# Modulation chunks, router logits and expert slots rearranged around the second norm of a two-layer trunk

## The chip, the cores and the metric

The kernel runs on one core of a Trainium2 chip. TensorE is called PE here, VectorE DVE, ScalarE ACT, GpSimd POOL; SP is the engine that issues most loads. The metric is the device time of one execution in microseconds (us), lower is better. All arithmetic is on 32-bit numbers; a large product is split into a high and a low part of each operand and done in three passes.

## The reference, cut to what matters

```python
for layer in range(DEPTH):                                   # DEPTH = 2
    sh1c, sc1c, g1c, sh2c, sc2c, g2c = modulation(c_ctx[None], w_mod[layer], b_mod[layer])
    sh1l, sc1l, g1l, sh2l, sc2l, g2l = modulation(c, w_mod[layer], b_mod[layer])
...
    xc = xc + g1c * oc                                       # oc, ol: attention and gating, projected out
    xl = xl + g1l * ol
    hc = rms_norm(xc, norm2[layer]) * (1 + sc2c) + sh2c      # the router's norm
    hl = rms_norm(xl, norm2[layer]) * (1 + sc2l) + sh2l
    xc = xc + g2c * ec_moe(hc, moe_router[layer], moe_w_gate[layer], moe_w_up[layer], moe_w_down[layer])
    xl = xl + g2l * ec_moe(hl, moe_router[layer], moe_w_gate[layer], moe_w_up[layer], moe_w_down[layer])

def modulation(cvec, w_mod, b_mod):
    m = jax.nn.silu(cvec) @ w_mod + b_mod                    # (1, 1024) by (1024, 6144), a layer
    return [p[:, None, :] for p in jnp.split(m, 6, axis=-1)]

def ec_moe(x, w_router, w_gate, w_up, w_down):               # 16 experts, each picks its own tokens
    logits = jnp.einsum('btd,de->bet', x, w_router, preferred_element_type=jnp.float32)
    aff = jax.nn.softmax(logits, axis=1)
    gate, idx = lax.top_k(aff, cap)                          # 64 of 512 latent, 16 of 128 context tokens
    xs = jax.vmap(lambda xb, ib: xb[ib])(x, idx)
    hid = jax.nn.silu(jnp.einsum('becd,edf->becf', xs, w_gate)) * jnp.einsum('becd,edf->becf', xs, w_up)
    y = jnp.einsum('becf,efd->becd', hid, w_down) * gate[..., None].astype(x.dtype)
```

The residual x is 640 tokens (512 latent, 128 context) by 1024.

## The kernel before, in words

**Modulation chunks.** The 2 x 6144 columns of `w_mod` are cut into 24 chunks of 512 columns, numbered 0 to 23; chunks 12 to 23 belong to the second layer. Of a layer's twelve chunks, the seventh and eighth (6, 7) are the shift of the router's norm, the ninth and tenth (8, 9 and 20, 21) its scale, the last two (10, 11 and 22, 23) the gate behind the experts. A chunk has five steps on three engines: SP loads its two halves of 1 MB; PE multiplies them into one PSUM bank (`mod_rows`); ACT copies that bank to the single buffer `mrow`; PE transposes `mrow` into another bank (`turn_mod`); DVE sums and adds the bias (`turned_mod`). Since there is one `mrow`, chunks go through one after the other. The table `MOD_AT` says by hand at which named place of the program each chunk is done, and every engine's code calls it at that place.

**Loads.** SP loads all weights in one order, written out in `plan_weights`, into four slots of 1 MB (`stage`). A slot is loaded again when its last reader is done: for a chunk's half when PE has multiplied it, for other weights when DVE has made the low part.

**The stretch around the change**, the same in both layers L: PE projects the attention's output (`out`, eight tiles) and DVE adds each to x; ACT squares the tiles, POOL adds the squares up, PE sums them over features (`norm_sum_of_two`), and DVE and ACT make the root (`root_of`, three Newton steps on DVE). Then, tile by tile for eight tiles, DVE scales (`scaled`), ACT adds the shift and makes the high part `h_hi`, DVE makes the low part `h_lo` (`rest`). PE multiplies the tiles by the router (`logits`, 48 matmuls); softmax over experts; the affinities are transposed so that DVE finds the best 64 by eight rounds of MAX, MAX_INDEX and MATCH_REPLACE (16 of the context tokens after two rounds). Meanwhile PE transposes h to token rows and ACT stores them to DRAM (`h_dram`); in the second layer it also stores x itself (`x out`). PE turns the chosen indices (`gates` for latent tokens, `gates ctx` for context tokens), ACT copies them to `gates` and `slots`, POOL gathers the rows of the first four experts, and the expert loop begins. Each expert has six weight pieces of 1 MB: g0, g1, u0, u1, d0, d1; ACT makes the high part of a piece and DVE the low part (`expert_split`). At the end of a layer POOL scatters each expert's rows into `acc_dram`, adding; after the last scatter the first layer's sum is reloaded into SBUF, PE transposes it (`to_features`), and the second layer starts. The place "acc" of `MOD_AT` is there, between the last expert and the wait for that reload.

**Order.** Each engine runs its instructions in the order in which its block of code is written, and waits on semaphores. `plan_psum` fixes by hand which bank each product uses; a bank is written again when its reader has freed it (`begin`, `emptied`).

In the code below, a place of `MOD_AT` named "out" stands between the norm's sum and the logits on PE, "apply" too; on DVE the "out" chunks come after the root and the "apply" chunks in the middle of the tile loop. The place "top" comes on PE ahead of the turned gates.

## Time and profile before

| | |
|---|---|
| median of 3 timed runs | 1496.43 us (1492.76 to 1499.8) |
| the profiled execution | 1502.66 us, of which the span is 1500.8 us |
| granted TensorE clock, mean | 0.926 of full speed |
| PE busy / DVE busy / ACT busy / POOL busy | 85% / 59% / 49% / 15% of the span |
| bytes moved | 323.19 MB, a mean of 215 GB/s |

The span is the time from the first to the last instruction; the profiled execution's own time is 1.9 us longer. The profiled execution is 0.4% above the median of the timed runs, so sums are made against its own time and then carried over to the median.

### The profile page before, as it was taken

The page shows a single profiled execution, that of the slowest core. Times are in us where ns is not written, and L with a number is a line of the kernel's source. Part 1 is how long each engine was busy: PE and PEld are TensorE (multiplying, and loading weights), DVE is VectorE, ACT ScalarE, POOL GpSimd, SP SyncE. Part 2 cuts the span into 40 slices and gives each one's busy share as a digit, 9 for nine tenths or more (in the row PEclk, how much of TensorE's full clock was granted, in tenths as well). Part 3 has the DMA queues.
Part 4 walks back from the last instruction along what each step waited for, and adds up shares of the span by engine and source line. Part 5 has one row for each costly group of instructions (what it writes and reads, how often), then busy time and mean ns, then how long its engine had stood idle before and what let it go on. Part 6 is the DMA issues. An engine that isn't in the chain of part 4 may idle for free.

```text
span 1500.8 us, 18072 instructions
## 1 busy us (share of the span) xinstructions
PE 1277.5 (85%) x7500; PEld 922.7 (61%) x7500; DVE 888.7 (59%) x989; ACT 737.0 (49%) x867; POOL 225.0 (15%) x129
## 2 busy tenths in 40 slices
PE   5799978997579998999659998999964999998991
PEld 3779736793356555556349994668923655565550
DVE  3611376425658877788374342553156888888883
ACT  2512247414447776777344214553144666666662
POOL 3000020020012222121150000000202023232230
PEclk9879989997779999999879999899987999999996
DMA  9711162006689999999882221002056999999985
GB/s 335 224 33 59 55 242 85 1 29 224 239 270 347 361 355 357 354 363 364 271 248 85 86 70 59 1 2 89 24 224 233 336 354 353 351 343 335 360 328 167
DMA packets 99047, 323.19 MB, mean 215 GB/s; under 512 B 6367, under 2 KB 30142, under 8 KB 82582
## 3 DMA queue, kind: packets, MB, share of 16 engines
q1 hardware_dynamic: 87360, 283.54, 52.5%
q0 software_dynamic: 9152, 30.53, 8.0%
q10 hardware_dynamic: 2454, 7.96, 1.3%
q8 instruction: 60, 0.98, 0.3%
q14 instruction: 21, 0.17, 0.0%
HBM read 298.20 MB, written 23.81 MB: 215 GB/s over the span
## 4 chain that ended last, share of the span: by engine, by line
PE 45%; DMA 23%; DVE 14%; ACT 13%; issue 3%; POOL 1%; ACTq 1%; SPq 0%; DVEq 0%; POOLq 0%
PE psum L802 42%; DMA stage<-in_moe_w_gate 9%; DVE w_lo L1742 8%; DMA stage<-in_moe_w_up 6%; ACT w_hi L1637 5%; ACT arena L1564 3%; DMA stage<-in_moe_w_down 3%; DMA acc_dram<-arena 2%; DVE arena L2012 2%; DMA stage<-in_w_mod 1%; ACT arena L1344 1%; POOL arena L686 1%; DMA arena<-acc_dram 1%; DMA arena<-h_dram,arena 1%; DVE arena L1924 1%
## 5 line engine op out<-in xcount | busy, mean ns | idle before, releaser
L1742 DVE TENSOR_TENSOR w_lo<-stage,w_hi 128x2048 fp32r<-128x2048 f32 (+1 forms) x216 | 490.4, 2279 | 224.6 <-ACT w_hi L1637 122.9
L1637 ACT ACTIVATE w_hi<-stage 128x2048 fp32r<-128x2048 f32 x192 | 366.7, 1914 | 150.2 <-DMA stage<-in_moe_w_gate 43.2
L802 PE MATMUL psum<-w_hi,h_hi 128*80 128x512 f32 (+1 forms) x848 | 335.2, 395 | 53.7 <-DVE w_lo L1742 36.4
L802 PE MATMUL psum<-w_lo,h_hi 128*80 128x512 f32 (+1 forms) x848 | 329.4, 388 | 0.0
L802 PE MATMUL psum<-w_hi,h_lo 128*80 128x512 f32 (+1 forms) x848 | 329.3, 388 | 0.0
L802 PE MATMUL psum<-h_hi,w_hi 128*128 128x320 f32 x672 | 212.1, 316 | 4.7 <-DVE h_lo L1786 4.7
L802 PEld LDWEIGHTS psum<-w_hi,h_hi 128*80 128x80 f32 (+1 forms) x848 | 132.0, 156 | 134.5 <-DVE w_lo L1742 39.8
L802 PE MATMUL psum<-h_lo,w_hi 128*128 128x320 f32 x672 | 210.5, 313 | 0.0
L802 PE MATMUL psum<-h_hi,w_lo 128*128 128x320 f32 x672 | 210.3, 313 | 0.0
L802 PEld LDWEIGHTS psum<-w_hi,h_lo 128*80 128x80 f32 (+1 forms) x848 | 132.0, 156 | 65.0 <-issue 3.3
L777 POOL DMA_INDIRECT acc_dram<-arena x32 | 98.8, 3088 | 486.1 <-ACT arena L1675 254.7
L802 PEld LDWEIGHTS psum<-w_lo,h_hi 128*80 128x80 f32 (+1 forms) x848 | 132.5, 156 | 54.3 <-issue 2.8
L802 PE MATMUL psum<-arena 128*64 128x128 f32 (+8 forms) x940 | 131.1, 386 | 24.6 <-ACT arena L1564 10.1
L1344 ACT ACTIVATE arena<-psum 128x256 f32<-128x256 f32 (+7 forms) x133 | 75.4, 616 | 139.7 <-PE psum L802 124.8
L802 PEld LDWEIGHTS psum<-h_hi,w_hi 128*128 128x128 f32 x672 | 128.8, 192 | 6.4 <-issue 6.4
L802 PEld LDWEIGHTS psum<-h_lo,w_hi 128*128 128x128 f32 x672 | 128.9, 192 | 0.2 <-issue 0.2
L802 PEld LDWEIGHTS psum<-h_hi,w_lo 128*128 128x128 f32 x672 | 128.8, 192 | 0.0
L802 PEld LDWEIGHTS psum<-arena 128*64 128x64 f32 (+4 forms) x940 | 77.5, 174 | 80.7 <-issue 55.5
L1564 ACT ACTIVATE arena<-psum,arena 128x640 f32<-128x640 f32 x64 | 50.3, 790 | 62.7 <-DVE arena L2012 62.7
L686 POOL TENSOR_TENSOR arena<-arena 128x640 f32<-128x640 f32 x24 | 39.0, 1626 | 270.6 <-ACT arena L1367 269.1
L1357 ACT ACTIVATE w_hi<-stage 128x2048 fp32r<-128x2048 f32 x22 | 41.9, 1910 | 66.8 <-PE psum L802 63.4
L1367 ACT ACTIVATE arena<-xT 128x640 f32<-128x640 f32 x32 | 23.0, 735 | 100.2 <-DVE xT L2070 73.1
(225 smaller groups left out, 1198.1 us busy)
## 6 DMA issues: line engine op xcount, KB each, us to landing
stage<-in_moe_w_gate SPq DMA_DIRECT2D x64, 1024.0 KB, 8.9
stage<-in_moe_w_up SPq DMA_DIRECT2D x64, 1024.0 KB, 8.8
stage<-in_moe_w_down SPq DMA_DIRECT2D x64, 1024.0 KB, 7.3
stage<-in_w_mod SPq DMA_DIRECT2D x48, 1024.0 KB, 7.3
stage<-in_ev_w_in SPq DMA_DIRECT2D x7, 1024.0 KB, 8.3
stage<-in_od_w_in SPq DMA_DIRECT2D x7, 1024.0 KB, 5.8
h_dram<-arena ACTq DMA_DIRECT2D x10, 512.0 KB, 3.2
stage<-in_ev_w_out SPq DMA_DIRECT2D x4, 1024.0 KB, 5.1
```

What stands on the lines that cost most here:

```text
L686: nc.gpsimd.tensor_tensor(rstd, rstd, sq[k % 2], ALU.add).then_inc(sq_added, 1)
L777: pool.indirect_dma_start(acc_dram[L], bass.IndirectOffsetOnAxis(slots[:, e:e + 1], 0), ysb[e % 2], None, compute_op=ALU.add).then_inc(sca ...
L802: return pe.matmul(o, w, x, start=first, stop=last, skip_group_check=True)
L1344: freeing(nc.scalar.activation(dst, src, ACT.Copy, **kw))
L1357: nc.scalar.activation(split_slot(w_hi, pc["q"], pc["n"]), slot(pc), ACT.Copy).then_inc(hi_ready, 1)
L1367: nc.scalar.activation(rstd if k == 0 else sq[k % 2], xT[:, k, :], ACT.Square).then_inc(sq_ready, 1)
L1564: ins = nc.scalar.activation(p[:, LKEYS * a:LKEYS * a + LKEYS], src[:, 0:LKEYS], ACT.Exp, bias=largest(i, a), accum_out=total(i, a))
L1637: nc.scalar.activation(split_slot(w_hi, q0), stage[:, PIECE * (p0 % SLOTS):PIECE * (p0 % SLOTS) + PIECE], ACT.Copy)\
L1742: return nc.vector.tensor_tensor(dst, src, hi.bitcast(F32), ALU.subtract)
L1924: then(nc.vector.tensor_tensor(x, x, rope_c, ALU.mult))
L2012: ins = nc.vector.tensor_reduce(largest(i, a), src[:, 0:LKEYS], AX.X, ALU.max, negate=True)
```

## The change

Chunks move. In both layers the scale chunks go to "sum" (8; 20), ahead of the norm's sum on PE, and to "root" (9; 21), between the root and the tiles; the first gate chunk (10; 22) is multiplied after that, but transposed among the logits and summed by DVE after the softmax. The second gate chunk goes to "rank" (11; 23), multiplied while DVE ranks and summed after the slots are copied. Chunk 12 is multiplied behind the context gates, and chunks 13 and 14 leave this stretch: they go to "acc", which now has four chunks instead of two. On PE the logits are no longer behind two finished chunks. The gates for latent tokens are copied by DVE right behind its ranking; those for context tokens stay on ACT, but ahead of its expert splits. In the second layer the turned gate rows (`gate rows`), a small trip through DRAM, go behind the first three expert splits on ACT and behind the first four gathers on POOL, and the load of the final gain goes to an earlier place and another buffer.

```diff
-MOD_AT = {"start": [0, 1, 2, 3], "qk": [4, 5], "first scores": [6, 7], (0, "out"): [8, 9], (0, "norm"): [], (0, "apply"): [10, 11], (0, "soft"): [],
-          (0, "top"): [12, 13, 14], "acc": [15, 16], "next norm": [17], "cq": [18, 19], (1, "out"): [20, 21], (1, "norm"): [],
-          (1, "apply"): [22, 23], (1, "soft"): [], (1, "top"): []}
+MOD_AT = {"start": [0, 1, 2, 3], "qk": [4, 5], "first scores": [6, 7], (0, "sum"): [8], (0, "root"): [9, 10],
+          (0, "rank"): [11], (0, "top"): [12], "acc": [13, 14, 15, 16], "next norm": [17], "cq": [18, 19], (1, "sum"): [20],
+          (1, "root"): [21, 22], (1, "rank"): [23], (1, "top"): []}
...
 (PE)
+                mod_rows(summed)
                 norm_sum_of_two((L, "norm", 1))
-                modulation((L, "out"))
-                modulation((L, "norm"))
-                modulation((L, "apply"))
+                turn_mod(summed)
+                mod_rows(rooted)
+                turn_mod(rooted)
+                mod_rows(later)
...
+                    if k == 4:
+                        turn_mod(later)
...
+                for c in ranked:
+                    mod_rows(c)
...
+                for c in ranked:
+                    turn_mod(c)
...
-                modulation((L, "top"))
                 pe.wait_ge(ranked_ctx, L + 1)
...
+                for c in last:
+                    mod_rows(c)
                 pe.wait_ge(topk_done, L + 1)
...
 (ACT)
-                    if k in (3, 6):
-                        modulation((L, "apply"), slice(0, 1) if k == 3 else slice(1, 2))
+                    if k == 3:
+                        modulation((L, "root"), slice(1, 2))
...
+                filled(act, (L, "gates ctx"))
+                src = bank((L, "gates ctx"))[CAP_L:CAP, :]
+                nc.scalar.activation(gates[CAP_L:CAP, :], src[:, 0:E], ACT.Copy)
+                freeing(nc.scalar.activation(slots[CAP_L:CAP, :], src[:, E:2 * E], ACT.Copy))
                 modulation((L, "top"))
...
-                filled(act, (L, "gates"))
-                src = bank((L, "gates"))[0:CAP_L, :]
-                nc.scalar.activation(gates[0:CAP_L, :], src[:, 0:E], ACT.Copy)
-                freeing(nc.scalar.activation(slots[0:CAP_L, :], src[:, E:2 * E], ACT.Copy))
...
 (DVE)
-                modulation((L, "out"))
-                modulation((L, "norm"))
...
-                    if k in (4, 7):
-                        modulation((L, "apply"), slice(0, 1) if k == 4 else slice(1, 2))
...
+                modulation((L, "root"), slice(1, 2))
...
                 nc.vector.tensor_copy(idxf[0:E, :], idx[0:E, :]).then_inc(topk_done, 1)
+                filled(dve, (L, "gates"))
...
+                nc.vector.tensor_copy(gates[0:CAP_L, :], src[:, 0:E])
+                freeing(nc.vector.tensor_copy(slots[0:CAP_L, :], src[:, E:2 * E]))
+                modulation((L, "rank"))
                 modulation((L, "top"))
```

How this moves the instructions shows best at two places on PE. In both, `stage,sP` is a chunk's multiplication (8 for a chunk), `cst,mrow` its transposes (4 for a chunk), and `arena,cst` with 512 or 128 columns the norm's sum. First PE's order in the first layer from the norm's sum to the first matmul of the logits (`h_hi,router_hi`), before:

```order
L802 MATMUL psum<-arena,cst 128x512
L802 MATMUL psum<-arena,cst 128x128
L802 MATMUL psum<-arena,cst 128x512
L802 MATMUL psum<-arena,cst 128x128
L802 MATMUL psum<-stage,sP 32x512 x16
L879 MATMUL psum<-cst,mrow 128x128 x8
L802 MATMUL psum<-stage,sP 32x512 x16
L879 MATMUL psum<-cst,mrow 128x128 x8
L802 MATMUL psum<-h_hi,router_hi 16x320
```

and with the change:

```order
L821 MATMUL psum<-stage,sP 32x512 x8
L821 MATMUL psum<-arena,cst 128x512
L821 MATMUL psum<-arena,cst 128x128
L821 MATMUL psum<-arena,cst 128x512
L821 MATMUL psum<-arena,cst 128x128
L898 MATMUL psum<-cst,mrow 128x128 x4
L821 MATMUL psum<-stage,sP 32x512 x8
L898 MATMUL psum<-cst,mrow 128x128 x4
L821 MATMUL psum<-stage,sP 32x512 x8
L821 MATMUL psum<-h_hi,router_hi 16x320
```

Four chunks ahead of the logits became three, one of them ahead of the sum and one without its transposes. Second, PE's order in the first layer from the transposed affinities to the rows of the first expert (L1260, later L1291); the forty transposes of h are L1226, later L1252, and the latent gates begin at L1245, later L1271. Before:

```order
L1226 MATMUL psum<-cst,arena 128x128 x40
L802 MATMUL psum<-stage,sP 32x512 x16
L879 MATMUL psum<-cst,mrow 128x128 x4
L802 MATMUL psum<-stage,sP 32x512 x8
L879 MATMUL psum<-cst,mrow 128x128 x8
L802 MATMUL psum<-cst,arena 16x16 x2
L1245 MATMUL psum<-cst,arena 64x16
L1246 MATMUL psum<-cst,arena 64x16
L1260 MATMUL psum<-cst,arena 128x80 x8
```

and with the change:

```order
L821 MATMUL psum<-stage,sP 32x512 x8
L1252 MATMUL psum<-cst,arena 128x128 x40
L898 MATMUL psum<-cst,mrow 128x128 x4
L821 MATMUL psum<-cst,arena 16x16 x2
L821 MATMUL psum<-stage,sP 32x512 x8
L1271 MATMUL psum<-cst,arena 64x16
L1272 MATMUL psum<-cst,arena 64x16
L898 MATMUL psum<-cst,mrow 128x128 x4
L1291 MATMUL psum<-cst,arena 128x80 x8
```

Three chunks with all their steps stood ahead of the gates; now two multiplications and one transpose do, and the other transpose stands behind them.

## Rows read from the trace of the kernel before

**Rows 1.** Stretches: time, busy time of each engine, granted TensorE clock, DMA share, GB/s.
```profile
402.05:419.07 17.02, 5.18 (x31) 2.88 (x23) 8.66 (x10) 7.41 (x9) 7.18 (x5) 0.50 0.71 270
437.00:700.00 263.00, 248.02 (x1156) 158.04 (x1155) 209.79 (x123) 186.38 (x135) 52.63 (x24) 0.98 1.00 351
733.00:739.00 6.00, 4.88 (x40) 1.77 (x40) 0.83 (x6) 2.48 (x4) 1.83 (x2) 1.00 0.45 74
739.00:748.40 9.40, 0.01 (x1) 0.01 (x1) 0.13 (x1) 0.00 (x0) 0.53 (x1) 0.65 0.77 279
```

**Rows 2.** Chain that ended last, first layer: start us, us, what was waited for.
```profile
351.10 10.72 DMA stage<-in_w_mod
361.86 1.93 PE psum L802 x8
...
371.30 7.97 PE psum L802 x48
...
393.41 14.29 DMA stage<-in_moe_w_gate
...
410.45 5.53 DMA arena<-h_dram,arena
```

**Rows 3.** Timeline of PE, first layer, the two halves of the norm's sum.
```profile
343.90 1.24 PE L802 MATMUL psum<-arena,cst 128*128 128x512 f32 x4
346.12 1.35 PE L802 MATMUL psum<-arena,cst 128*128 128x512 f32 x4 [0.98 <-ACT arena L1367]
```

**Rows 4.** Timeline of DVE, then ACT, first layer, chunks within the norm (idle time in brackets).
```profile
353.08 0.19 DVE L1828 TENSOR_REDUCE mod<-psum 128x8 f32<-128x32 f32 x1 [0.21 <-PE psum L879]
...
364.88 0.19 DVE L1828 TENSOR_REDUCE mod<-psum 128x8 f32<-128x32 f32 x1 [3.16 <-PE psum L879]
...
371.34 0.19 DVE L1828 TENSOR_REDUCE mod<-psum 128x8 f32<-128x32 f32 x1 [0.82 <-PE psum L879]
...
371.77 1.56 DVE L1742 TENSOR_TENSOR h_lo<-arena,h_hi 128x640 fp32r<-128x640 f32 x2
...
360.77 0.57 ACT L1344 ACTIVATE mrow<-psum 128x512 f32<-128x512 f32 x1
```

**Rows 5.** Timeline of DVE, POOL and PE, first layer, ranking's end to first expert.
```profile
401.85 0.18 DVE L2100 CAST arena<-arena 16x64 f32<-16x64 uint32 x1
...
410.45 2.37 POOL L768 DMA_INDIRECT arena<-h_dram,arena  x1 [69.76 <-ACT arena L1651]
...
415.55 0.90 POOL L768 DMA_INDIRECT h_lo<-h_dram,arena  x1 [0.30 <-issue]
...
416.11 1.30 PE L1260 MATMUL psum<-cst,arena 80*128 80x80 f32 x8 [9.50 <-DMA arena<-h_dram,arena]
419.07 0.72 PE L802 MATMUL psum<-w_hi,h_hi 128*80 128x512 f32 x1 [1.65 <-DVE h_lo L1742]
```

**Rows 6.** Timeline of PE, DVE and POOL, second layer, norm to first expert.
```profile
1086.14 1.24 PE L802 MATMUL psum<-arena,cst 128*128 128x512 f32 x4
...
1122.05 0.31 PE L802 MATMUL psum<-h_hi,router_lo 128*16 128x320 f32 x1
...
1158.77 0.71 PE L802 MATMUL psum<-w_hi,h_hi 128*80 128x512 f32 x1 [1.65 <-DVE h_lo L1742]
...
1145.05 6.67 DVE L1742 TENSOR_TENSOR w_lo<-stage,w_hi 128x2048 fp32r<-128x2048 f32 x3
...
1148.94 3.65 POOL L768 DMA_INDIRECT arena<-h_dram,arena  x1 [4.66 <-ACT arena L1651]
```

**Rows 7.** Timeline of PE and POOL between the layers; landing times of acc_dram, 730-760.
```profile
733.06 3.64 PE L802 MATMUL psum<-stage,sP 128*32 128x512 f32 x32 [1.20 <-ACT arena L1675]
...
738.57 0.96 POOL L789 DMA_DIRECT2D arena<-acc_dram  x1 [3.89 <-DMA acc_dram<-arena]
...
DMA to landing us min/median/max: 5.0/7.4/9.8
```

**Rows 8.** All transfers of acc_dram over the span, time from issue to landing.
```profile
DMA to landing us min/median/max: 2.6/9.5/14.3
```

More of the change, by code:

```diff
@@ L242, in plan_psum @@
             p.add((L, "out", m), [2 * (m % 3), 2 * (m % 3) + 1], "dve")
+        (summed,), (rooted, later) = MOD_AT[(L, "sum")], MOD_AT[(L, "root")]
+        ranked, last = MOD_AT[(L, "rank")], MOD_AT[(L, "top")]
+        p.add(("mod rows", summed), [4], "act")
         p.add((L, "norm", 1), [6, 7], "dve")
-        p.ring = 0
-        mod((L, "out")), mod((L, "norm")), mod((L, "apply"))
-        one((L, "logits"), "act", 2)
-        one((L, "logits turned"), "dve")
-        mod((L, "soft"))
-        one((L, "aff"), "act"), one((L, "aff ctx"), "act")
-        for t in range(NT):
-            one((L, "h", t), "act", 2)
-        if L == LAYERS - 1:
-            one("gate rows", "act")
-            for t in range(NT):
-                one(("x out", t), "act", 2)
-        mod((L, "top"))
-        one((L, "gates ctx"), "act"), one((L, "gates"), "act")
+        p.add(("mod turned", summed), [5], "dve")
+        p.add(("mod rows", rooted), [0], "act"), p.add(("mod turned", rooted), [1], "dve")
+        p.add(("mod rows", later), [2], "act")
+        p.add(("mod turned", later), [3], "dve", in_order=False)
+        p.add((L, "logits"), [4, 5], "act")
+        p.add((L, "logits turned"), [6], "dve")
+        p.frees(("mod turned", later))
+        p.add((L, "aff"), [4], "act"), p.add((L, "aff ctx"), [5], "act")
+        for c in ranked:
+            p.add(("mod rows", c), [6], "act")
+        for t in range(NT):
+            p.add((L, "h", t), [2 * (t % 3), 2 * (t % 3) + 1], "act")
+        for c in ranked:
+            p.add(("mod turned", c), [6], "dve", in_order=False)
+        if L == LAYERS - 1:
+            for t in range(NT):
+                p.add(("x out", t), [2 * ((t + 2) % 3), 2 * ((t + 2) % 3) + 1], "act")
+        p.add((L, "gates ctx"), [7], "act")
+        for c in last:
+            p.add(("mod rows", c), [4], "act")
+        p.add((L, "gates"), [5 if L == 0 else 2], "dve")
+        for c in last:
+            p.add(("mod turned", c), [7], "dve", in_order=False)
+        for c in ranked + last:
+            p.frees(("mod turned", c))
+        if L == LAYERS - 1:
+            p.add("gate rows", [7], "act")
+        p.ring = 0
         if L == LAYERS - 1:
@@ L311, in plan_weights @@
             out(2), out(3)
-        mod((L, "out")), mod((L, "norm")), mod((L, "apply")), mod((L, "soft")), mod((L, "top"))
+        mod((L, "sum")), mod((L, "root")), mod((L, "rank")), mod((L, "top"))
         for m in range(6 * E):
@@ L1246, in _ @@
                 pe.transpose(bank((L, "gates"))[0:CAP_L, E:2 * E], idxf[0:E, :], ident[0:E, 0:E]).then_inc(psum_full, 1)
-                if MOD_AT[(L, "top")]:
-                    emptied(pe, ("mod turned", MOD_AT[(L, "top")][-1]))
+                for c in last:
+                    turn_mod(c)
+                    emptied(pe, ("mod turned", c))
                 if L == LAYERS - 1:
-                    emptied(pe, ("x out", NT - 1))
+                    pe.wait_ge(modulated, 1)
+                    begin("gate rows")
+                    pe.transpose(bank("gate rows")[0:2 * KD, 0:P], mod_blocks_of(L, 5), ident).then_inc(psum_full, 1)
+                if L == LAYERS - 1:
+                    emptied(pe, "gate rows")
                 emptied(pe, (L, "gates"))
@@ L1600, in _ @@
                 squares_for_pool(L, 1, (L, "T", len(STEPS) - 1, 2))
+                modulation((L, "sum"))
                 root_of(L, 1)
-                modulation((L, "out"))
-                modulation((L, "norm"))
+                modulation((L, "root"), slice(0, 1))
                 shifted(L, 1)
@@ L1770, in norm @@
                 if (L, which) != (0, 0):
-                    root_of((L, "norm", which))
+                    root_of((L, "norm", which), meanwhile=MOD_AT[(L, "sum")] if which == 1 else ())
+                if which == 1:
+                    modulation((L, "root"), slice(0, 1))
                 def scaled(k):
@@ L1791, in norm @@
                     return
-                modulation((L, "out"))
-                modulation((L, "norm"))
                 for k in range(KD + 2):
```

73 lines of the change are left out of this document (40 added, 33 removed).

## The prediction

> **What bounds the kernel now.** I read the busy shares by stretch first [rows 1]. In the expert loop (437 to 700 us) the DMA engines are busy all the time at 351 GB/s, and PE is busy 248 of 263 us: the loop goes at the pace of its weights, and nothing in this change touches that. Just ahead of it, from 402 to 419, no engine is busy even 60% of the time and PE works 5.2 of 17.0 us at half the clock. There a chain of single steps sets the end, and a step that goes from the chain goes from the total. So the second view is the chain that ended last [rows 2]. In the first layer's norm it runs over the load of a modulation chunk (10.72 us), that chunk's second half on PE, and the logits, 48 matmuls in one piece of 7.97 us; further on over the load of an expert's weights and the gather of its rows. The reader should see that the chunks and the expert weights stand in this chain only because they stand in a queue: neither the logits nor the slots need their results. The timelines then give the sizes.
>
> **Term 1, the norm and the logits (first layer).** Ahead of the sum, PE now has chunk 8. Two chunks take 3.64 us [rows 7], so one takes 1.82; the sum waits 0.98 us for ACT's last square [rows 3], so the sum ends 1.82 - 0.98 = 0.84 later. Given back: DVE sums chunk 8 while ACT makes the root, and only chunk 9 is left behind the root, which takes away an idle 0.21 and a pair of short instructions of some 0.2 us each [rows 4]: 0.6. Net 0.2 later at the first tile. In the tile loop DVE loses two waits for a turned chunk, 3.16 and 0.82 us, each with its pair of short sums [rows 4]: 3.6 and 1.2. One copy of a chunk stays on ACT, 0.57 [rows 4]; ACT and DVE work nearly in step there, so I charge 0.5. The last low part was ready at 371.77 + 1.56 = 373.3 [rows 4] and comes at 373.3 + 0.2 - 4.8 + 0.5 = 369.2.
>
> The logits start at 371.30 before, when nearly all tiles are ready, and end at 379.27 [rows 2]. With the change PE takes each tile as it comes: about (369.2 - 353.8) / 8 = 1.9 us a tile, where the first tile is scaled right behind the chunk at 353.1 [rows 4], against 7.97 / 8 = 1.0 us of work. Only the last tile's work is left over: 1.0. PE will have idled ahead, so the clock may be the lower one; half a chunk took 1.93 [rows 2] against 1.82 for a whole one, a factor of 2.1, so the last tile may take 2.1 and chunk 10's transposes, now after the fifth tile, may still push by 1. That is 370.2 to 372.3; I take 371.0, nearer the fast end since each tile has slack. Gain 379.27 - 371.0 = 8.3 (7.0 to 9.1).
>
> The work is hidden only if chunk 10's load is there when ACT copies it at the fourth tile, 360.77 before [rows 4]. Its load starts when chunk 8 is multiplied, now at 344 to 346; with the 10.72 us of the slowest load of the chain [rows 2] it lands by 357. If that cover were gone, the 3.16 would come back.
>
> **Second layer.** The same moves. The norm's sum starts at 1086.14 and the logits end at 1122.05 + 0.31 [rows 6]; with the first layer's new length, 371.0 - 343.9 = 27.1 [rows 3], they end at 1113.2. Gain 9.1 (7.8 to 9.9); it is larger because the same stretch took longer here.
>
> Between logits and ranking nothing on the path grows: DVE's sum of chunk 10 stands where it waits for ACT anyway, and PE's chunk 11 stands behind the transposed affinities. It delays the forty transposes of h and so ACT's stores by about 2 to 4 us, but the ranking ends 22.8 us after the logits do [rows 2, 5].
>
> **Term 2, from the ranking's end to the first expert.** First layer: DVE ends at 402.03, POOL gathers at 410.45, PE has the rows at 416.11 and starts the expert at 419.07 [rows 5]: 17.04 us. The first 8.4 are PE finishing chunks 13 and 14 ahead of the gates, and ACT having its expert splits ahead of the slots. With the change come two small transposes on PE, two small copies on DVE (0.18 as the last cast [rows 5]) and three hand-overs: 1.1 us. Queued behind DVE's new wait are chunks 11 and 12 (1.2 us) and the splits of g0 and g1 (6.67 / 3 = 2.2 each [rows 6]), done 6.7 us after the ranking, ahead of their use.
>
> The gather's issue took 2.37 us, a later one 0.90 [rows 5], the second layer's first 3.65 [rows 6]: the long ones ended just after DVE splits that ran beside them, at 1145.05 + 6.67 = 1151.7 in the second layer, the short one ran beside none. The Trainium skill (SBUF — State Buffer, Who interferes with whom) states that a VectorE instruction with two SBUF inputs and a GpSimd instruction that reads SBUF exclude each other; these rows agree. With the change the first gather starts while DVE sums chunks, ahead of the splits, so I expect about 0.9, and 2.37 as the bound. Then as before 416.11 - 410.45 - 2.37 = 3.3 to the rows on PE, and 2.96 to the expert. Sum 1.1 + 0.9 (2.4) + 3.3 + 3.0 = 8.3 (9.7). Gain 7.3 to 8.7; I take 8.2.
>
> Second layer: 1158.77 - 1145.05 = 13.7 [rows 6]; no chunks stood here, only ACT's splits. New obstacle: PE now waits for ACT to copy the gate rows, behind three splits. ACT's part before that (h, x, now one chunk more) ends near the ranking's end; with 6.67 as a bound for three splits [rows 6] PE is let go 6 to 7 us after the ranking, so the expert starts after 8.3 to 10.3. Gain 3.4 to 5.4; I take 4.4. POOL now waits for the context gates too and has the gate-row loads behind four gathers; the fifth gather waits for the first expert's rows in any case.
>
> SP loads a layer's fifth expert piece only after the first gather (SP's code for that piece), so the weight stream moves ahead with it and the gain passes on to the end of the loop.
>
> **Term 3, between the layers.** Chunks 13 and 14, 4.2 MB, now come here. PE multiplies at 733.06, and in that moment the loads of 15 and 16 may start; the last scatter lands after 5.0 and the reload, issued at 738.57, after 9.8 [rows 7]. At 351 GB/s the loads take 11.9 us. The DMA engines were idle 0.55 of 6.0 and 0.23 of 9.4 us [rows 1]: 5.5 us of room. Lower bound near 11.9 - 5.5 = 6.4, or 4 if the loads go faster than in the loop; upper bound 12, nothing overlapped. The reload is waited for by PE, then DVE, then all of the second layer. I take 7.
>
> The Trainium skill (DMA: Bandwidth & Descriptors, Queues, rings and completion order) says that each DMA engine takes turns between the queues that have work, a packet at a time. By that rule the reload does not wait for the loads issued ahead of it but shares with them and is slowed all the same. The trace has a like case: over the whole span, mostly beside the loads of the expert loop, transfers of `acc_dram` land after 9.5 us at the median [rows 8], the lone scatter after 5.0 [rows 7].
>
> **Sum.** 8.3 + 9.1 + 8.2 + 4.4 - 7 = 23.0 us. The profiled execution took 1502.66, so 1479.7 for such an execution; it stands 6.2 above the median of 1496.43, so 1473.4 for the median. The terms' bounds together: 25.5 to 33.1 less 12 to 4, so 13.5 to 29.1, or 1467 to 1483.
>
> **Rivals.**
> - *Between the layers it costs far more.* The scatter lands after 14.3 us [rows 8] instead of 5.0 [rows 7] and the reload gets what is left: 9.3 + 8 = 17 instead of 7, so 1483. For it: a chain of two transfers meets 4 MB. Against: the loads are over by about 747.
> - *The norm doesn't speed up as said*: the wait for a turned chunk comes back inside the loop, at chunk 10, 3.2 and 1 us a layer; total 15, so 1481. Against: its load has four us to spare.
> - *The earlier expert start is not passed on*, because another weight sets the stream: both slot gains are lost, total 10.4, so 1486. Against: the wait on the gather in SP's code. For: u0 and u1 now come only after chunk 12 is multiplied.
> - *Slower: the expert loop runs longer at half clock.* PE goes into it after thinner work; the stretch ahead stands at 0.50 already [rows 1]. An expert takes about 17.7 us of which PE is busy 16.7 (248 of 263 [rows 1]); at half clock PE needs 33, so 16 us an expert. One expert more in each layer is 32: 1505. It decides from about two experts in all. Against: 0.98 over the whole loop.
>
> **From these to the numbers.** Forecast 0.72, first rival 0.11, second 0.08, third 0.06, last 0.03. The timed runs reach 3.5 us to either side of their median, which widens 1467 to 1483 to 1464 to 1486; the first three rivals lie within that, so about 0.1 is left out for terms that I have not seen. A difference under 0.5% (7.5 us, the limit of what a measurement of this kernel can tell from none) means above 1489: a part of the third rival and unseen costs, 0.05; slower by as much 0.03; faster 0.92.
>
> **What would show it.** Right: DVE has no idle over 1 us between the first scaled tile and the last low part; logits end some 27 us after the norm's sum begins; POOL's first gather comes about 1.1 us after the ranking's last cast and lasts about 0.9; the reload between the layers lands after 14 to 18 us instead of 9.8. Wrong: a wait of ACT or DVE for chunk 10, PE waiting for the gate rows' copy beyond the gathered rows, a granted clock under 0.9 in the expert loop, or a scatter and reload of over 25 us.

## The result, and the profile after

The changed kernel is faster, by less than half of the forecast: 1488.96 us in the median of 20 runs (1481.63 to 1497.06) against 1499.3 for the kernel before in the same comparison (1488.17 to 1507.96). The ratio is 0.9934, 95% interval 0.9915 to 0.9954. A second comparison gave 0.9945 (0.9917 to 0.9973). The forecast, 1473.4 against a median of 1496.43, was a ratio of 0.985. The profiled execution took 1487.11 us, its span is 1485.2, the granted clock over the span 0.933 (0.926 before).

The views below answer to the groups of before in their order. First the stretches of [rows 1]: time, busy time of each engine, granted TensorE clock, DMA share, GB/s. They are the hand-over from ranking to experts in layer 0, the expert loop, and the two parts of the time between the layers (last scatter, then reload).

```profile
393.93:405.17 11.24, 2.63 (x15) 1.99 (x15) 6.25 (x11) 1.04 (x2) 6.31 (x5) 0.50 0.44 130
437.00:700.00 263.00, 245.49 (x1158) 155.91 (x1156) 213.32 (x125) 190.74 (x138) 55.11 (x25) 1.00 1.00 357
715.20:722.60 7.40, 4.43 (x36) 1.25 (x36) 0.36 (x2) 2.48 (x3) 1.41 (x2) 1.00 0.75 191
722.60:744.00 21.40, 9.97 (x45) 3.17 (x46) 0.96 (x6) 1.20 (x2) 0.96 (x1) 0.54 0.91 339
```

The hand-over has shrunk from 17.02 to 11.24 us, and the loop is as full as it was. Between the layers 15.4 us have become 28.8, and the DMA engines, which stood at 0.45 and 0.77 there, now stand at 0.75 and 0.91.

VectorE in layer 0's norm, answering to [rows 4]; the bracket is the idle time ahead and its releaser. The first line shown is the first scaled tile, the last one the last low part:

```profile
353.98 1.94 DVE L1804 SCALAR_TENSOR_TENSOR arena<-xT,amul,arena 128x512 f32<-128x512 f32 x4
...
363.10 0.83 DVE L1768 TENSOR_TENSOR h_lo<-arena,h_hi 128x640 fp32r<-128x640 f32 x1 [0.26 <-ACT h_hi L1429]
...
368.22 1.56 DVE L1768 TENSOR_TENSOR h_lo<-arena,h_hi 128x640 fp32r<-128x640 f32 x2 [0.83 <-ACT h_hi L1429]
```

The waits for turned chunks, 3.16 and 0.82 us in [rows 4], are gone. The last low part is ready at 369.78 (forecast 369.2), and TensorE's timeline has the last of the logits 1.3 us later:

```profile
370.80 0.31 PE L821 MATMUL psum<-h_hi,router_lo 128*16 128x320 f32 x1
```

They end at 371.1; the forecast was 371.0, the kernel before 379.27 [rows 2].

The hand-over in layer 0 ([rows 5]): end of the ranking and slots on VectorE, then ScalarE's stores of the router's rows, GpSimd's gather, TensorE.

```profile
393.75 0.18 DVE L2130 CAST arena<-arena 16x64 f32<-16x64 uint32 x1
394.31 0.17 DVE L2135 COPY arena<-psum 64x16 f32<-64x16 f32 x1 [0.38 <-PE psum L1272]
394.40 0.16 DVE L2136 CAST arena<-psum 64x16 uint32<-64x16 f32 x1
```
```profile
379.01 0.36 ACTq L1650 DMA_DIRECT2D h_dram<-arena  x1
...
386.53 1.02 ACT L1375 ACTIVATE arena<-psum 128x1024 f32<-128x1024 f32 x1 [3.21 <-DMA h_dram<-arena]
387.58 0.33 ACTq L1650 DMA_DIRECT2D h_dram<-arena  x1
```
```profile
397.22 1.79 POOL L780 DMA_INDIRECT arena<-h_dram,arena  x1 [56.63 <-DMA h_dram<-arena]
```
```profile
402.21 1.30 PE L1291 MATMUL psum<-cst,arena 80*128 80x80 f32 x8 [6.90 <-DMA arena<-h_dram,arena]
405.17 0.71 PE L821 MATMUL psum<-w_hi,h_hi 128*80 128x512 f32 x1 [1.65 <-DVE h_lo L1768]
```

The slots are ready 0.63 us behind the ranking, but GpSimd gathers only 2.66 us after that. It waits for the last store of rows, which ScalarE issued at 387.58, after 3.21 us of waiting for the first store to leave its buffer. In the chain of waits:

```profile
387.58 8.70 DMA h_dram<-arena
```

The hand-over in layer 1 ([rows 6]) has another late part. GpSimd, then TensorE, then ScalarE:

```profile
1135.37 0.99 POOL L780 DMA_INDIRECT arena<-h_dram,arena  x1 [56.33 <-ACT arena L1661]
```
```profile
1140.97 1.33 PE L1291 MATMUL psum<-cst,arena 80*128 80x80 f32 x8 [5.36 <-ACT small L1375]
1143.95 0.71 PE L821 MATMUL psum<-w_hi,h_hi 128*80 128x512 f32 x1 [1.65 <-DVE h_lo L1768]
```

```profile
1126.28 1.02 ACT L1375 ACTIVATE arena<-psum 128x1024 f32<-128x1024 f32 x1 [2.92 <-DMA h_dram<-arena]
...
1135.11 5.51 ACT L1670 ACTIVATE w_hi<-stage 128x2048 fp32r<-128x2048 f32 x3
```

Ranking ended at 1132.37. The gather waits for ScalarE's copy of the context's slots (L1661), behind all of ScalarE's x tiles; TensorE then waits for the copy of the gate rows behind three splits of weights. The gathered rows had landed by then, 4.0 us after the gather's issue, at 1139.4: the gate rows cost TensorE another 1.6 us. ScalarE itself had waited 2.92 us for the first store of rows to leave its buffer, so that its splits began 2.7 us behind the ranking's end.

Between the layers ([rows 7]) TensorE, from the release by the last y, and GpSimd with scatter and reload:

```profile
715.23 2.78 PE L821 MATMUL psum<-stage,sP 128*32 128x512 f32 x24 [1.20 <-ACT arena L1701]
...
731.58 1.93 PE L821 MATMUL psum<-stage,sP 128*32 128x512 f32 x8 [2.34 <-DMA stage<-in_w_mod]
739.41 1.94 PE L821 MATMUL psum<-stage,sP 128*32 128x512 f32 x8 [5.90 <-DMA stage<-in_w_mod]
...
743.99 1.27 PE L866 MATMUL psum<-cst,arena 128*128 128x128 f32 x5
```
```profile
715.46 1.40 POOL L789 DMA_INDIRECT acc_dram<-arena  x1 [7.94 <-ACT arena L1701]
722.60 0.97 POOL L808 DMA_DIRECT2D arena<-acc_dram  x1 [5.74 <-DMA acc_dram<-arena]
...
DMA to landing us min/median/max: 6.8/11.5/16.2
```

The scatter lands after 6.8 us and the reload after 16.2, at 738.8 (5.0 and 9.8 before). TensorE does not take it up then: it waits until 739.41 for the second half of chunk 16, multiplies it, has it copied and turned, and turns the first rows of x at 743.99.

Pieces of the span, in us, each from the start or end of one instruction to that of another in the timelines; the profiles called "again" and the last three kernels are those of the runs below. "Norm to ranking" goes from VectorE's first use of the norm's sum to the ranking's end, "to first expert" and "to y" from the ranking's end to the first expert's first matmul and to the last y, "between" from that y to TensorE's first turn of x, "attention" from there to VectorE's first use of the norm's sum in layer 1.

```
kernel         norm to     to first  to y  between  attention  norm to     to first  to y
               ranking 0   expert 0                            ranking 1   expert 1
before         54.5        17.0      331.0   15.4     341.3     55.4        13.7      327.6
before again   54.6        17.7      328.1   15.6     341.4     55.4        13.5      329.8
changed        45.7        11.2      321.2   28.8     342.7     45.7        11.6      324.7
changed again  46.1        11.1      322.3   28.7     342.5     45.7        10.8      327.0
rows_first     46.1         8.8      318.2   28.5     340.2     45.8        10.7      327.2
early_two      45.8        13.4      322.3   15.4     341.9     45.7        11.3      326.8
best           45.8         9.4      318.8   15.3     342.3     45.7        10.4      325.0
```

### The profile page after: what moved, and what is told of

Read it like the earlier page. It is cut to its first block, busy times and chain, and to the rows that moved or that the text cites. A ratio compares the mean times of both kernels' runs of the same rounds, so it can differ in the third digit from the quotient of the medians.

```text
span 1485.2 us, 18074 instructions
## 1 busy us (share of the span) xinstructions
PE 1272.3 (86%) x7500; PEld 920.3 (62%) x7500; DVE 888.5 (60%) x993; ACT 737.2 (50%) x863; POOL 224.5 (15%) x129
## 4 chain that ended last, share of the span: by engine, by line
PE 47%; DMA 21%; DVE 15%; ACT 13%; issue 3%; POOL 1%; ACTq 0%; SPq 0%; POOLq 0%; DVEq 0%
PE psum L821 44%; DVE w_lo L1768 8%; DMA stage<-in_moe_w_up 7%; ACT w_hi L1670 5%; DMA stage<-in_moe_w_down 4%; DMA stage<-in_moe_w_gate 4%; ACT arena L1595 3%; DMA stage<-in_w_mod 2%; DVE arena L2042 2%; DMA h_dram<-arena 2%; DMA acc_dram<-arena 2%; POOL arena L703 1%; DVE h_lo L1768 1%; ACT arena L1375 1%; ACT arena L1424 1%
## 5 line engine op out<-in xcount | busy, mean ns | idle before, releaser
L2100 DVE SCALAR_TENSOR_TENSOR xT<-psum,mod,xT 128x320 f32<-128x320 f32 (+2 forms) x48 | 18.2, 434 | 88.1 <-PE psum L821 88.1
```

What stands on the lines that cost most here:

```text
L2100: ins = nc.vector.scalar_tensor_tensor(xT[:, m, tk], src, mod[:, L, 2, m, g:g + 1], xT[:, m, tk], ALU.mult, ALU.add)
```

## The experiments

### Chunk 16 behind the norm's sum, its loads held or not

```diff
-          (0, "rank"): [11], (0, "top"): [12], "acc": [13, 14, 15, 16], "next norm": [17], ...
+          (0, "rank"): [11], (0, "top"): [12], "acc": [13, 14, 15], "next norm": [16, 17], ...
```

SP waits for the reload ahead of the first load of "next norm", so this also holds chunk 16's load. The second kernel lets it go out and waits ahead of chunk 17's, as before:

```diff
-                    if L > 0 and pc["key"] == ("mod", MOD_AT["next norm"][0], 0):
+                    if L > 0 and pc["key"] == ("mod", MOD_AT["next norm"][-1], 0):
```

With the loads held: 

> The changed kernel with chunk 16 (half of the attention gate, first needed at layer 1's out-projection) taken out of the stretch between the layers: its two loads wait for the reload of x, its columns stand behind the norm's sum. From the last y of layer 0 to the first turn of the reloaded x the changed kernel takes 28.8 us, the kernel before 15.4. Theory 'traffic and queue': the reload shares the DMA engines with the loads of chunks 15 and 16 (16.2 us from issue to landing against 9.8), and TensorE stands behind chunk 16 in its order when the reload is there (5.2 us). Then without chunk 16 both shrink: reload lands in 10 to 11 us, stretch 16 to 19 us, time 0.990 to 0.995 of the changed kernel, 0.984 to 0.988 of the one before. Rival 'the scatter sets it': last scatter and reload are slow whatever else is loaded: the stretch stays over 23 us, time within 0.4% of the changed kernel, 0.990 to 0.995 of the one before.

With the loads free: 

> As the run before it, but chunk 16's loads go out without waiting for the reload, as in the changed kernel; only its columns on TensorE stand behind the norm's sum. It tells traffic from queue. Queue alone: TensorE is free when the reload lands, so the stretch falls by the 5.2 us that it stood behind chunk 16, to about 23.5 us, reload still 16 us from issue to landing; traffic alone: the stretch stays at 28 to 29 us. If both count, it lies about 5 us under the changed kernel and 5 us above the run with the held loads: 0.990 of the kernel before.

Between the layers both did what was said: 28.8 us became 18.8 with the loads held and 23.7 with them free. In the held kernel's chain the reload follows the scatter and TensorE takes it up at once:

```profile
716.24 6.88 DMA acc_dram<-arena
...
723.42 11.27 DMA arena<-acc_dram
...
734.73 1.13 PE psum L866 x4
...
757.16 8.99 DMA stage<-in_od_w_in
```

So 5.1 us of the loss of 13.4 were TensorE standing behind chunk 16, and 4.9 the traffic of its loads; 3.4 are left with the other chunks there. The time did not follow: 1492.86 us, 0.9952 of the kernel before (0.9921 to 0.9983), and 1498.23, 0.9993 (0.9965 to 1.0022). The last line shows where the gain went, to the weights of layer 1's in-projection. SP's issues, held kernel:

```profile
700.38 36.68 SPq L638 DMA_DIRECT2D stage<-in_w_mod  x10
756.31 14.66 SPq L638 DMA_DIRECT2D stage<-in_od_w_in  x6
```

In the changed kernel they begin at 739.79. The staging ring has four pieces, chunks 16 and 17 are four pieces, and none is free until TensorE has multiplied them, now behind the norm's sum. VectorE splits two of those weights ahead of the norm, so "attention" grew from 342.7 to 355.6 and 356.8. Against the changed kernel that gives a loss of 3 and 9 us, which is about what the ratios lost (1 to 3 and 7 to 9). The rival of the expectation, that scatter and reload are slow whatever else is loaded, is out, since the reload landed after 11.27 us instead of 16.2; the price of a chunk here is set by the ring as well.

### The kernel before, with only chunks 13 and 14 moved

```diff
-          (0, "top"): [12, 13, 14], "acc": [15, 16], ...
+          (0, "top"): [12], "acc": [13, 14, 15, 16], ...
```

> The kernel before with only chunks 13 and 14 moved from the end of layer 0's ranking to the stretch between the layers (in all else the kernel before). If the move costs what the profiles of the two kernels differ by there (13.4 us: stretch 15.4 to 28.8), less what chunks 13 and 14 cost ahead of the first expert before (at most 4 us), the time is 1.006 to 1.009 of the kernel before. Rival 'the two stretches differ by chance of the runs, or the loss was shared by the rest of the change': 0.998 to 1.002.

It took 1501.84 us, 1.0018 of the kernel before (0.9988 to 1.0047). The stretch between the layers is again 28.6 us, with the same wait in its chain:

```profile
723.34 3.64 PE psum L802 x32
...
727.18 20.12 DMA stage<-in_w_mod
...
747.34 1.94 PE psum L802 x8
...
752.12 0.87 PE psum L847 x4
```

So the loss of 13 us belongs to this move alone. The expectation had the other side wrong: from ranking to last y it gained 8 to 11 us, not 4 at most, for the first expert starts 9.6 us behind the ranking instead of 17. This one line gives layer 0 the whole gain at the slots, with slots still evicted by ScalarE, and takes it back between the layers. What made those slots late in the kernel before was the load in [rows 2] for which ScalarE's splits waited ahead of them: SP issued the first gate weights at 392.30, behind the chunks' loads, and in this kernel at 362.26, so two splits are done at 397.9, ahead of the ranking's end at 403.08.

### What makes layer 0's gather late: three tries

Expert 0's up weights held until the stores have landed:

```diff
+                    if what == "u0":
+                        sp.wait_ge(h_out[0], 16 * 2 * (L + 1))
+                        for s in (1, 2, 3):
+                            sp.wait_ge(h_out[s], 16 * (L + 1))
                     expert_piece(0, what)
```

> The changed kernel with the loads of expert 0's up weights (u0, u1) held until all stores of the normed rows have landed, in both layers. Theory 'stores share with the weights': in layer 0 the last store lands in under 5 us instead of 8.7, GpSimd gathers at about 1.1 us behind the slots instead of 2.7, the first expert starts 9 to 10 us behind the ranking instead of 11.2, and TensorE does not wait for u0. Rival 'stores are slow by themselves': landing stays 7 us or more, start at 11 us; in that case, or if u0 comes late, TensorE waits ahead of the up weights.

A fifth buffer, without the hold:

```diff
-        htok = [arena[:, at:at + D] for at in (0, 1024, 4096, 5120)]
+        htok = [arena[:, at:at + D] for at in (0, 1024, 4096, 5120, 3072)]
...
-                    if t == 4:
-                        act.wait_ge(h_out[0], 16 * (2 * L + 1))
```

> The changed kernel with a fifth buffer for the normed rows, so that the fifth tile's eviction does not wait for the first store. Theory 'ScalarE's wait makes the last store late': in layer 0 the last store is issued about 3 us earlier (384 for 387.6) and all five land by 391 to 394 instead of 396.3, gather at 1.5 us behind the slots, first expert 9 to 10 us behind the ranking instead of 11.2. Rival 'the DMA engines set it': the stores land at the same time, as they and the weights share the same engines: 11 us.

Both, with the hold until the gather:

```diff
+                    if what == "u0":
+                        sp.wait_ge(gathered[0], 16 * (E // AHEAD * L + 1))
                     expert_piece(0, what)
```

> The changed kernel with the fifth buffer, and with the loads of expert 0's up weights held until its rows are gathered, so that neither the stores nor the first gather share the DMA engines with them. Theory 'sharing sets the hand-over': stores landed as with the earlier hold, gather 0 takes 3 to 4.5 us from issue to landing instead of 4.9 (6.7 with the loads held only until the stores landed), the first expert starts 7.5 to 9 us behind the ranking in layer 0. Rival 'the loads are then late': TensorE waits ahead of the up weights for as long as it gained, so that layer 0's last y comes no earlier behind the ranking than in the changed kernel (321.2 us).

The first expert started 11.3, 13.3 and 16.8 us behind the ranking (11.2 in the changed kernel), and the last y of layer 0 came 320.9, 325.1 and 326.3 us behind it (321.2): none was a gain that the single profiles can tell. With the first hold the stores are out in time and GpSimd gathers 1.5 us behind the ranking, but the gather takes 6.74 us, as the held loads had gone out at 384.2. The chain of that kernel:

```profile
386.86 6.74 DMA arena<-h_dram,arena
```

With five buffers ScalarE waits for no store, and the last store, issued at 378.67, still lands as late as 389.68, 4.2 us behind the ranking's end: the five stores take 6.0 to 11.0 us beside the expert's weights, which SP issued from 368.72 on.

```profile
378.67 11.01 DMA h_dram<-arena
```

With both, the rows are there early and the first expert waits for something else: ScalarE takes the split of the held u0 ahead of the rows' split, in program order. Its chain, and TensorE's timeline:

```profile
400.93 7.85 DMA stage<-in_moe_w_up
408.80 1.91 ACT w_hi L1669
410.71 0.60 ACT h_hi L1682
```
```profile
412.21 0.72 PE L822 MATMUL psum<-w_hi,h_hi 128*80 128x512 f32 x1 [9.86 <-DVE h_lo L1767]
```

The single times of these kernels (1476.08, 1485.6 and 1498.31 us) say little; the last section shows why.

### The rows ahead of the chunk

TensorE turns the router's rows, and ScalarE evicts and stores them, ahead of chunk 11 (23 in layer 1):

```diff
-                for c in ranked:
-                    mod_rows(c)
                 for t in range(NT):
                     begin((L, "h", t))
                     ...
+                for c in ranked:
+                    mod_rows(c)
```

> The changed kernel with the router's rows turned, evicted and stored ahead of the modulation chunk that stands there (11 in layer 0, 23 in layer 1), not behind it. The stores go out about 2.5 us earlier, and the expert's gate weights, whose slots that chunk frees, are loaded 2 to 5 us later. Theory 'the chunk ahead of the rows makes the stores late': ScalarE no longer waits 3.2 us for the first store, all stores have landed before the ranking ends, GpSimd gathers 1.1 to 1.5 us behind the slots instead of 2.7, and the first expert starts 9 to 10 us behind the ranking in layer 0 instead of 11.2 (as in the kernel before with chunks 13 and 14 moved: 9.6). Rival 'the DMA engines owe the same bytes whatever the order': the gather is slower by what the stores gain (as with the loads held), 11 us again.

```profile
393.05 1.00 POOL L780 DMA_INDIRECT arena<-h_dram,arena  x1 [55.53 <-DVE mod L1854]
```
```profile
397.09 1.30 PE L1291 MATMUL psum<-cst,arena 80*128 80x80 f32 x8 [4.43 <-DMA arena<-h_dram,arena]
400.04 0.71 PE L821 MATMUL psum<-w_hi,h_hi 128*80 128x512 f32 x1 [1.65 <-DVE h_lo L1768]
```

The last store, issued at 381.37, now lands at 392.1, beside the slots (ready at 391.9), and GpSimd gathers 1.8 us behind the ranking's end at 391.26. (The releaser in its line is the VectorE instruction right behind the slots' copy.) The first expert starts 8.8 us behind the ranking, 2.4 sooner than in the changed kernel. The stores had been late by their place in TensorE's and ScalarE's order, and by what that place made them share: here the first three go out ahead of the gate weights, issued at 379.19, and land after 2.7 to 3.1 us; in the changed kernel they go out behind them (376.11) and land after 7.4 to 9.1. More buffers left the stores late, and held loads moved the wait to the gather. From ranking to last y 318.2 us is also the shortest of layer 0 in the table. The one run took 1479.7 us.

### The context's slots on VectorE in layer 1

```diff
+                filled(dve, (L, "gates ctx"))
+                src = bank((L, "gates ctx"))[CAP_L:CAP, :]
+                nc.vector.tensor_copy(gates[CAP_L:CAP, :], src[:, 0:E])
+                freeing(nc.vector.tensor_copy(slots[CAP_L:CAP, :], src[:, E:2 * E]))
                 filled(dve, (L, "gates"))
...
                 up(0)
+                if L == LAYERS - 1:
+                    emptied(pe, "gate rows")
```

The copies are taken out of ScalarE's code, in both layers, and so is TensorE's earlier wait for the gate rows.

> The changed kernel with the context's gates and slots evicted by VectorE too (ahead of the others), not by ScalarE behind its x tiles, and with TensorE's wait for the gate rows' eviction moved from ahead of the first expert's rows to behind its up weights. Theory 'ScalarE's queue is what layer 1's hand-over waits for': GpSimd's first gather issues 1.1 to 1.5 us behind the slots instead of 2.4, first expert's matmuls 8.5 to 9.5 us behind the ranking instead of 11.6 in layer 1, layer 0 about unchanged (11.2). Rival 'the gather itself or the splits of the weights are next': 11 us or more.

Layer 1's first expert starts 9.85 us behind the ranking (11.6 and 10.8 in the changed kernel's two profiles), layer 0's 11.3 as before. The gather is issued at 1125.27, 1.4 us behind the ranking's end (3.0 and 2.2 in the changed kernel); then TensorE waits for the gathered rows themselves:

```profile
1130.66 1.30 PE L1291 MATMUL psum<-cst,arena 80*128 80x80 f32 x8 [5.58 <-DMA arena<-h_dram,arena]
```

ScalarE's queue was the cause of the late gather, but not of the late expert: the gather now takes 5.3 us to land instead of 4.0, so its rows are there 6.7 us behind the ranking, as in the changed kernel (7.0 and 6.3). What is gained is TensorE's wait for the gate rows, which had let it go 1.6 and 1.5 us later than the rows. And "to y" in layer 1 is 325.3 us, within the changed kernel's 324.7 to 327.0: not a gain that the end of the loop shows. The one run took 1477.65 us.

### All chunks of layer 0 two places earlier

```diff
-          "qk": [4, 5], "first scores": [6, 7], (0, "sum"): [8], (0, "root"): [9, 10],
-          (0, "rank"): [11], (0, "top"): [12], "acc": [13, 14, 15, 16], ...
+          "qk": [4, 5, 6, 7], "first scores": [8, 9], (0, "sum"): [10], (0, "root"): [11, 12],
+          (0, "rank"): [13], (0, "top"): [14], "acc": [15, 16], ...
```

> The changed kernel with all of layer 0's later chunks moved two places earlier: chunks 6 and 7 join 4 and 5 behind the q and k rotations of layer 0, 8 and 9 stand at the first scores, 10, 11 and 12 around the router's norm, 13 and 14 at the ranking, and 15 and 16 alone between the layers, as in the kernel before. The weights then load where the DMA engines are 0.1 to 0.4 busy. Theory 'the move of 13 and 14 gives the gain back': from the last y to the first turn of x 17 to 19 us instead of 30.5, the gains at the norm, ranking and slots stay, and TensorE pays two chunks of 3 us ahead of the scores at most: time 0.982 to 0.989 of the kernel before, 7 to 13 us under the changed kernel's. Rival 'whatever is taken from there comes back at the next wait for weights' (as when chunk 16 alone was moved behind the norm): the in-projection of layer 1 starts no earlier, time within 0.3% of the changed kernel's.

It took 1479.26 us, 0.9872 of the kernel before (0.9841 to 0.9903), below the changed kernel's interval. Its chain between the layers holds no chunk any more:

```profile
712.52 1.12 ACT arena L1701
...
719.32 9.65 DMA arena<-acc_dram
...
729.01 1.13 PE psum L866 x4
```

The stretch is 15.4 us again and "attention" stays at 341.9: nothing is given back. (The 30.5 and the 17 to 19 of the expectation count to the turn of the next tiles, 1.7 us later.) Of the 13.4 us that come back here the median fell by 9 to 10, so by the medians two more chunks ahead of the scores cost some 4, within an interval of 9 us. The profiles say rather 6: layer 0's norm comes at 345.4 us, where a kernel without this move has it at 339.8 at nearly the same clock (0.97 and 0.96 from 50 to 100 us); with the edits together, below, it comes at 355.0 against 348.2 to 349.3, all at 0.81.

### The changed kernel and the kernel before once more, and the edits together

> The changed kernel itself once more, beside the kernel before and the run below on one chip, and for a second profile of it. The pieces of the two profiles shown so far add up to a gain of 16 us, the medians of 20 runs each to 10. Theory 'the difference is the draw of single runs': the ratio is again 0.991 to 0.996, and the pieces that no edit touches (up to the router's norm of layer 0; either expert loop) differ from the first profile of it by several us, while the stretch of the ranking (45.7 us from the norm's sum to its end) and the stretch between the layers (30 us) repeat within 1 us. Rival 'a piece of the change is worse than its profile showed': one of these two differs by over 2 us.

> The kernel before itself, for a second profile of it. Of the two kernels' profiles the pieces add up to a gain of 14 to 16 us, of the medians to 9 or 10. Theory 'the first profile of before had a long stretch of experts': from the end of layer 0's ranking to the last y it took 331.0 us; if it now takes 325 to 327, the gain there is 4 to 5 us and not 9, and the pieces add up to the medians. Rival 'the pieces repeat': 330 us or more again (ranking 54.5 us behind the norm's sum in layer 0 and 55.4 in layer 1, 17.2 us between the layers), and the difference lies in the draws of stretches that the change does not touch.

The pieces repeat. In layer 0, norm to ranking is within 0.4 us in each kernel and the stretch between the layers within 0.2. "To y" was 328.1 us in the second profile of before instead of 331.0, which is half to three quarters of the step that the theory asked for (325 to 327); it lies between theory and rival. (The 30 and the 17.2 us of the two expectations count to the turn of the next tiles, as above.) The second profile of before took 1498.41 us, of the changed kernel 1488.25.

The best edits together (the last three sections):

> Three edits together: the chunks moved two places earlier (0.9872 of the kernel before by itself), the context's slots evicted by VectorE with the later wait for the gate rows (1.6 us in layer 1's hand-over), and the router's rows ahead of the chunk. If the gains add up: 0.983 to 0.986 of the kernel before, 14 to 18 us under the changed kernel in the same call less what its clock draws differ by. Rival 'the hand-over is bound by the DMA engines': 0.987, as with the moved chunks alone.

It took 1480.0 us, 0.9896 (0.9851 to 0.9940), which the moved chunks alone reach as well. From layer 0's norm to the end it is the shortest, 1121.3 us against 1125.8 for the moved chunks alone and 1137.0 and 1140.3 for the changed kernel. In its profile that norm came at 355.0 us instead of 345.4, at a lower clock on the way (last section). Whether the added edits are worth anything is not settled by these runs.

## Why the prediction was wrong

Averages of two profiles each, from the table, against the prediction's terms. One thing has to be allowed for: the pieces begin at VectorE's first use of the norm's sum, and the chunk now ahead of that sum (8; 20) delays it. The two lines are VectorE's first use of it in layer 0, before and changed; the idle time ahead is 2.27 and 3.08 us in both layers and both profiles of each kernel:

```profile
347.50 0.82 DVE L1763 TENSOR_SCALAR arena<-psum 128x640 f32<-128x640 f32 x1 [2.27 <-PE psum L802]
```
```profile
348.22 0.82 DVE L1789 TENSOR_SCALAR arena<-psum 128x640 f32<-128x640 f32 x1 [3.08 <-PE psum L821]
```

These 0.8 us, which the prediction counts in term 1, are taken off it here; in layer 1 the column "attention" holds them.

```
                                   forecast   pieces
term 1, layer 0 (norm, logits)       8.3        7.8
term 1, layer 1                      9.1        8.9
term 2, layer 0 (to last y)          8.2        7.8
term 2, layer 1                      4.4        2.8
term 3, between the layers          -7        -13.3
layer 1's attention                  0         -0.4
sum                                 23.0       13.6
```

**Term 1 was right**, place by place: the two waits went, the norm's sum comes 0.8 us later as was said, the logits end 0.1 us from where they were put, and layer 1 gains more.

**Term 2 left out what the slots were a rival to.** "Three hand-overs: 1.1 us" counted only the slots' way to GpSimd. In layer 0 the prediction saw that chunk 11 delays ScalarE's stores by 2 to 4 us and covered it with the 22.8 us from logits to ranking; but the stores take until 396.3, behind the ranking, as the first weights of the expert share the DMA engines with them. With the rows ahead of the chunk the hand-over is 8.8 us against 8.3 forecast. In layer 1 TensorE waits for the copy of the gate rows, as the prediction said, but 10.8 to 11.6 us was measured against its 8.3 to 10.3. It let ScalarE's part ahead of the splits end near the ranking's end; it ended 2.7 and 2.0 us behind it in the two profiles, after waits of 2.92 and 2.10 us for the first store's buffer. GpSimd's wait for the context's copy, which the prediction names and prices at nothing, made the gather late too, but its rows were there 1.5 us before TensorE was let go.

The gather took 0.99 us to issue ahead of VectorE's splits (layer 1) and 1.79 where it began beside them (layer 0). The dependence on the splits held, then, but the 0.9 us forecast for layer 0 did not come, as the late gather ran into them. The Trainium skill's rule on VectorE and GpSimd (SBUF — State Buffer, Who interferes with whom), which the prediction cited, agrees with these two rows.

**The term that failed is term 3**: 7 us (4 to 12) forecast, 13.4 and 13.1 measured in two pairs of profiles, and 13.2 (15.4 to 28.6) when chunks 13 and 14 alone are moved. The step that failed is that the price was worked out from the loads alone, 11.9 us less 5.5 us of room, with 12 as the upper bound; what the moved chunks do to TensorE's order was put at nothing. TensorE takes its work in order, and the fourth chunk's second half, its copy and its turn stand ahead of x: the reload landed at 738.8 and x was taken up at 743.99, 5.2 us later. The kernel with chunk 16 behind the norm's sum and its loads free shows the same size, 5.1.

The traffic itself was under-priced by little: the reload landed after 16.2 us instead of 9.8 and the scatter after 6.8 instead of 5.0, together 8.2 us against 7. So of the 5.5 us of room 3.7 were used. The Trainium skill's rule that the prediction cited (DMA: Bandwidth & Descriptors, Queues, rings and completion order) would have the reload slowed by the loads beside it, and the trace agrees. The first rival came nearer in size (17) but not in mechanism: its scatter of 14.3 us took 6.8.

**What stays open.** The pieces give 13.6 us, the two comparisons 10.3 and 8.9, with intervals of 4 to 13 us. The four profiled executions themselves differ by 12.9 us between the kernels. The first profiled execution of the kernel before stood 3.4 us above the median of the first comparison, that of the changed kernel 1.9 below its own, and single executions of one kernel spread over 11 to 20 us. So the remaining 3 to 5 us may be the draw; no run here shows a place for them.

## What to carry to other kernels

A chunk of work that is moved out of one queue enters others: count its place in the in-order engine (who stands behind it), its buffers in the ring (which load waits for them), and its bytes (which transfer on the path shares the engines), and look first for a stretch where both the engine and the DMA engines have room: two chunks cost some 4 to 6 us ahead of layer 0's scores and 13 between the layers. Where a step is released by several results, speeding up the last one is worth only the distance to the next last: list all of them with their times at the new release. A gain at one hand-over should be followed to the next wait for weights before it is counted.

## What was not expected of the hardware

The granted TensorE clock differs between executions of code that no edit touches, and the norm of layer 0 comes up to 10 us earlier or later with it. The stretch from 50 to 100 us, TensorE busy nearly throughout, in the kernel before and in the one with the up weights held; the last three figures of a line are granted clock, DMA share and GB/s:

```profile
50.00:100.00 50.00, 49.40 (x341) 40.97 (x340) 22.08 (x30) 16.87 (x25) 0.00 (x0) 0.81 0.36 113
```
```profile
50.00:100.00 50.00, 49.40 (x397) 44.20 (x397) 20.90 (x28) 16.81 (x24) 0.00 (x0) 1.00 0.32 104
```

At 0.81 the norm of layer 0 comes at 347.5 to 349.3 us (five profiles), at 0.86 at 344 to 346 (four), at 0.96 to 1.00 at 339 to 340 (three); the two kernels with all chunks two places earlier are left out, as they have more work ahead of it. The mean of 0.81 hides two levels: the clock is at 1.00 from about 53 us and at 0.50 (1.2 of 2.4 GHz) from about 83 to 103, while TensorE stays busy; in the other kernel it stays at 1.00. In the 8 us ahead of the fall, 76 to 84, the engine was busy for 7.4 us in both. What decides between them no run here shows.
